# Expert combination matmuls taken in rounds of four slots instead of two

**Profile.** One profiled execution on the slowest core, in us unless ns is written; L12 is line 12 of the kernel. 1 busy time (PEld: TensorE's weight loads), 2 busy tenths in 40 slices (PEclk: granted clock), 3 DMA queues, 4 the chain that ended last, 5 costly groups with the idle time before them and its releaser, 6 DMA issues.

```text
span 3596.0 us, 35395 instructions
## 1 busy us (share of the span) xinstructions
PE 2660.2 (74%) x11810; PEld 1304.3 (36%) x11810; DVE 2376.3 (66%) x6243; ACT 413.4 (11%) x954; POOL 2384.7 (66%) x2118
## 2 busy tenths in 40 slices
PE   6758677788767797777777777687777777767666
PEld 5634223443434344442334323343344333313211
DVE  3585767777576776876477765777476766847642
ACT  1101100023100231111000110111000110000000
POOL 0145776667745777667766676667766776677876
PEclk8778878898888898999889999899998989887779
DMA  5577999999999999999999999999999999999999
GB/s 178 194 270 291 385 335 410 376 396 368 403 383 393 371 350 397 395 413 396 404 411 399 410 395 411 394 412 406 405 412 393 402 388 406 387 406 375 328 378 371
DMA packets 374617, 1348.47 MB, mean 375 GB/s; under 512 B 60962, under 2 KB 72418, under 8 KB 350370
## 3 DMA queue, kind: packets, MB, share of 16 engines
q0 software_dynamic: 304128, 1107.43, 79.2%
q1 hardware_dynamic: 70306, 238.77, 17.1%
HBM read 1339.73 MB, written 6.31 MB: 374 GB/s over the span
## 4 chain that ended last, share of the span: by engine, by line
POOL 32%; DMA 25%; PE 16%; DVE 13%; issue 12%; SPq 2%; ACT 1%; DVEq 0%; POOLq 0%; ACTq 0%
POOL u_ring L671 16%; POOL v_ring L682 16%; DMA v_ring<-down_rows,codesT 13%; DMA wbuf<-weights 7%; PE ps L772 6%; PE ps L727 5%; DMA u_ring<-up_rows,codes 4%; DVE u_ring L1540 3%; DVE arena L1510 2%; PE ps L949 1%; DVE idx L1510 1%; DVE top_c L1510 1%; DVE top_v L1510 1%; DVE vals L1510 1%; SPq L578 1%
## 5 line engine op out<-in xcount | busy, mean ns | idle before, releaser
L727 PE MATMUL ps<-v_ring,Z 128*32 128x512 f32 x4096 | 1309.4, 696 | 582.5 <-DMA v_ring<-down_rows,codesT 440.5
L1540 DVE CUSTOM_DVE_ANT_0 u_ring<-u_ring,xn 128x1024 f32<-128x1024 f32 x1056 | 1262.1, 1219 | 649.3 <-DMA u_ring<-up_rows,codes 648.8
L671 POOL DMA_INDIRECT u_ring<-up_rows,codes x1056 | 1215.3, 1151 | 696.5 <-issue 303.8
L682 POOL DMA_INDIRECT v_ring<-down_rows,codesT x1056 | 1168.2, 1106 | 499.6 <-issue 301.3
L727 PEld LDWEIGHTS ps<-v_ring,Z 128*32 128x32 f32 x4096 | 241.0, 119 | 1357.1 <-DMA v_ring<-down_rows,codesT 762.3
L772 PE MATMUL ps<-wbuf,xT 128*128 128x256 f32 (+2 forms) x1856 | 463.1, 411 | 122.5 <-DMA wbuf<-weights 93.7
L772 PEld LDWEIGHTS ps<-wbuf,xT 128*128 128x128 f32 (+1 forms) x1856 | 370.3, 207 | 242.4 <-DMA wbuf<-weights 91.7
L949 PEld LDWEIGHTS ps<-xT,wbuf 128*128 128x128 f32 x2304 | 289.0, 204 | 165.4 <-issue 114.0
L949 PE MATMUL ps<-xT,wbuf 128*128 128x128 f32 (+1 forms) x2304 | 313.2, 293 | 41.2 <-DMA wbuf<-weights 40.3
L1510 DVE MAX8 vals<-arena 128x8 f32<-128x128 f32 (+1 forms) x288 | 68.9, 280 | 112.5 <-ACT arena L1345 111.6
L905 PE MATMUL ps<-kT,qT 96*128 96x512 f32 (+3 forms) x192 | 84.0, 549 | 19.8 <-DVE nb L1514 16.6
(11 more groups left out here) (308 smaller groups left out, 2130.4 us busy)
## 6 DMA issues: line engine op xcount, KB each, us to landing
wbuf<-weights SPq DMA_DIRECT2D x188, 1024.0 KB, 8.2
u_ring<-up_rows,codes POOLq DMA_INDIRECT x1056, 9.4
v_ring<-down_rows,codesT POOLq DMA_INDIRECT x1056, 9.4
wbuf<-weights SPq DMA_DIRECT2D x9, 768.0 KB, 4.0
resid<-x_prompt SPq DMA_DIRECT2D x8, 512.0 KB, 6.8
table<-decay_in SPq DMA_DIRECT2D x8, 512.0 KB, 10.0
wbuf<-weights SPq DMA_DIRECT2D x8, 512.0 KB, 6.8
table<-ffn_w SPq DMA_DIRECT2D x8, 512.0 KB, 6.9
```

Source lines behind the costliest of these rows:

```text
L671: pool.indirect_dma_start(out=u_ring[:, i % U_RING, :], out_offset=None, in_=up_rows, in_offset=bass.IndirectOffsetOnAxis(ap=codes[:, t % ...
L682: pool.indirect_dma_start(out=v_ring[:, v % V_RING, :], out_offset=None, in_=down_rows, in_offset=bass.IndirectOffsetOnAxis(ap=codesT[:, t ...
L727: mm = pe.matmul(acc[32 * c:32 * c + 32, half, :], (Zs if t == TILES else Z)[:, at:at + GS], v_ring[:, v % V_RING, half * 512:(half + 1) * ...
L1540: dve.tensor_tensor_reduce(u, u, xn[:, t % 2], 1.0, 0.0, ALU.mult, ALU.add, dots[:, k:k + 1]).then_inc(dot_done, 1)
```

**Old kernel.**

- median of 3 runs: 3602.0 us (3597.76 to 3607.33)
- profiled execution, own time: 3597.76 us
- its span: 3596.0 us
- PE busy: 2660.2 us (74%)
- DVE busy: 2376.3 us (66%)
- GpSimd busy: 2384.7 us (66%)
- ACT busy: 413.4 us (11%)
- moved: 1348.47 MB, mean 375 GB/s
- mean granted TensorE clock: 0.874

**Reference program.**

```python
def peer_block(xb, w_peer_q, sub_keys1, sub_keys2, peer_u, peer_v):
    ...
    experts = e1 * PEER_KEYS + e2                       # n x 8 heads x 16
    g = jax.nn.softmax(vs, axis=-1).astype(xb.dtype)
    act = jax.nn.gelu(jnp.einsum('nd,nhkd->nhk', xb, peer_u[experts]), approximate=False)
    return jnp.einsum('nhk,nhkd->nd', g * act, peer_v[experts])
```

**Change tried.** A round of TensorE now takes four slots, one for each column group, where it took two: for the first 512 columns the four matmuls of groups 0 to 3, then the four of the second 512 columns, each of which counts up `v_done`. The order of the slots, the places in `Z`, the gathers and the ring of 9 are as they were. There are 8 rounds in a group in place of 16, so a pace point lets TensorE advance in multiples of four slots. ScalarE writes `Z` at slot 4 of the next group (it was 2), VectorE makes the coefficients at slot 2 (it was 1), and in tile 1 one slot moves between two pace points.

```diff
@@ -446,7 +446,7 @@
-        FRONTS[1] = [3, 3, 3, 3, 3, 8] + [2] * 6 + [1] * H + [2, 2] + [4, 3, 4, 3, 4, 4, 4, 4, 3, 4] + [2, 2, 2, 2, 1, 2]
+        FRONTS[1] = [3, 3, 3, 3, 4, 7] + [2] * 6 + [1] * H + [2, 2] + [4, 3, 4, 3, 4, 4, 4, 4, 3, 4] + [2, 2, 2, 2, 1, 2]
@@ -716,12 +716,11 @@
-                last = r >= 14 and g == (0 if t == TILES else GROUPS - 1)
+                last = r == 7 and g == (0 if t == TILES else GROUPS - 1)
                 for half in range(2):
-                    for j in range(2 * r, 2 * r + 2):
-                        c = j % 4
-                        v = t * SLOTS + g * GS + j
-                        at = (j if t == TILES else 8 * c + j // 4) * GS
+                    for c in range(4):
+                        v = t * SLOTS + g * GS + 4 * r + c
+                        at = (4 * r + c if t == TILES else 8 * c + r) * GS
                         if half == 0:
                             pe.wait_ge(v_in[v % V_RING], 16 * (v // V_RING + 1))
                         mm = pe.matmul(acc[32 * c:32 * c + 32, half, :], (Zs if t == TILES else Z)[:, at:at + GS],
@@ -1144,15 +1143,15 @@
             def rounds(done, upto):
-                for n in range(max(done - GS, 0) // 2, max(upto - GS, 0) // 2):
-                    v_round(n // 64, n // 16 % GROUPS, n % 16)
+                for n in range(max(done - GS, 0) // 4, max(upto - GS, 0) // 4):
+                    v_round(n // GS, n // 8 % GROUPS, n % 8)
...
-            for r in range(16):
+            for r in range(8):
                 v_round(TILES, 0, r)
@@ -1194,7 +1193,7 @@
-                    if at % GS == 2 and at > GS:
+                    if at % GS == 4 and at > GS:
                         make_Z(*divmod(at // GS - 1, GROUPS))
@@ -1543,7 +1542,7 @@
-                    if i % GS == 1 and i > GS:
+                    if i % GS == 2 and i > GS:
                         make_coefs(*divmod(i // GS - 1, GROUPS))
```

**Outcome.** New time over old: 1.0087, so slower.

The kernel after takes 3634.01 us (median; 3627.19 to 3640.57) against 3599.88 us before: ratio 1.0087, 95% interval 1.0065 to 1.0108. Its profiled span is 3630.8 us.

What follows compares the result with a forecast made beforehand. The prediction took DMA transfers to bound the kernel from about 308 us on. It summed 3602 - 15 (PE time) - 4 + 2 (coarser release at the end) to about 3585 us, range 3540 to 3632 us.

Steps and rivals of the forecast that it cites:

- the sum: Whole-kernel forecast: 3602 - 15 - 4 + 2, about 3585 us; the 2 us was for coarser release in the last 50 us.
- The saving of PE time: At PE's changed matmuls: four-wide rounds take 1.9 us, saving 0.66 us per four slots, 170 us over 256 rounds.
- 1.94 us beside 2.33 us: At PE's old rounds: four matmuls take 1.94 us, eight in two successive rounds 2.33 us, so neighbours already overlap across rounds.
- The step from PE's busy time to the end: From PE's 5% of the chain, 180 us: a quarter would be 45 us, full DMA engines give back perhaps a third, 15 us.
- The prediction's own premise: From about 308 us on, transfers hold the core: DMA engines busy for 0.92 to 1.02 of the stretches cited.
- The forecast of GpSimd's wait: At the v buffers: some of GpSimd's 198 us of waiting for PE to free them shrinks too.
- the rival: At the ring of nine: rows freed four at a time lengthen GpSimd's waits 20%, delaying u gathers; 3,640 us; slower had 0.29.

**Why the prediction was wrong.**

The prediction was 3585 us, range 3540 to 3632; measured were 3634 us against 3600 us before (ratio 1.0087).

1. **The main cause was not in the sum.** Each group of 32 slots is handed on in three steps: VectorE makes the coefficients, ScalarE writes them into the sparse matrix Z, and only then can TensorE (PE) start on the group. The change also moved VectorE's step from slot 1 to slot 2 of the next group; the prediction gave that line no term and no rival. It is the cause of most of the loss: with the changed kernel as it is but for tile 1's old pace table, the time was 3636.39 us (1.0101); with the coefficients also back at slot 1 it was 3611.39 us (1.0036). Three kernels with late coefficients gave 1.0087, 1.0098 and 1.0101, three with early ones 1.0013, 1.0025 and 1.0036, whatever their order of matmuls.

2. **How the slot costs.** VectorE works in order. At 12 of the 31 group turns of the prompt a pace point stands between slots 1 and 2 (with tile 1's old table), and the coefficients can then fall behind a piece of unrelated work. At one such turn, with only the place of the coefficients differing, gelu to Z took 12.5 us against 8.5 us, PE stood 17.16 us against 12.57 us, and GpSimd's next gather of v rows waited 7.13 us for a free buffer against 3.84 us; the 17 us behind the turn then moved 338 GB/s against 413 GB/s. In sum, ScalarE's wait for the coefficients was 177.8 us against 82.4 us and PE's for Z 182.1 us against 118.9 us. Where no such gap opens the DMA engines are full (1.03 of the stretch behind this turn with early coefficients, 0.90 with late ones), so a gap costs time: behind three such turns the way from one group's gelu to the next took 5 to 8 us longer. Part of that is made up elsewhere; the whole difference is 25 us.

3. **The saving of PE time was mis-sized, and put down to the wrong part of the change.** The prediction gave the four-wide order 0.66 us for every four slots, 170 us in all. It took eight rows of the trace for four slots; they are two, as each matmul has two rows (4096 for 1,024 slots of two matmuls). Four slots took 5.11 us before (1309.4 / 256), where it had 2.56, and 4.20 us after (1076.1 / 256). It also set 1.94 us beside 2.33 us: the first stands at a granted clock of 0.50, the second at 1.00. That the measured fall, 233 us, is of the same order as the 170 us is luck. Advancing by four slots in the old order gave 144 us of it (1309.4 to 1165.6); the four-wide order itself gave 72 us with early coefficients (1165.6 to 1093.3) and 54 us with late ones (1130.1 to 1076.1). That matmuls of different column groups overlap was right. The Trainium skill, "TensorEngine Tiling (Array Packing)", "Key Properties", says that different tiles can execute matmuls in parallel; the trace agrees, as behind a group turn two slots on two column groups took 3.63 us and four slots on four groups 3.64 us.

4. **The step from PE's busy time to the end failed.** It credited 15 us, a quarter of PE's share of the chain of waits and a third of that, and had no ground for either. With early coefficients, the four-wide order in place of the old order took 84 us from PE's busy time (2560.5 to 2476.8), gave 89 us more of waiting for v rows (454.6 to 543.7), and left the time within the intervals (1.0025 and 1.0013). The prediction's own premise, DMA engines busy for 1.00 to 1.02 of the stretches, already pointed to PE only waiting longer.

5. **The forecast of GpSimd's wait had the wrong sign, and the rival the wrong mechanism.** The 198 us of waiting for PE at the v gathers were to shrink; they became 311.0 us. The rival, a ring freed four at a time that ends at 3,640 us, came near the time by the wrong road. The old kernel advancing by four slots waits 292.1 us there and takes 3603.31 us (1.0013, no difference that can be measured), and with one v buffer fewer it waits 312.2 us and takes 3616.41 us (1.0036). So microseconds of that wait can't be carried over one for one. One turn suggests why: while PE stood, the gathers issued earlier kept the transfers at 409 to 411 GB/s, with the late coefficients and before the change. The changed kernel with its matmuls back in the old order stayed at 3634.27 us (1.0098).

6. **The clock is not the cause of most of the loss.** The mean granted clock fell from 0.874 to 0.815, but with early coefficients and a clock of 0.812 the changed kernel took 3611.39 us.

What stays open: a rest of 0.1 to 0.4% in the kernels with early coefficients. Advancing by four, the four-wide order and the lower clock may each have a part; the intervals overlap. That the later coefficients would hurt the two-wide kernel without units of four as well wasn't tried.

**What to carry to other kernels.**

Where one engine's small result releases another's next batch, ask what stands ahead of it in that engine's program order, not how many slots later it is: one index step can cross a piece of unrelated work. Count the rows of a trace against the program's own loops before they are priced; here one matmul was two rows. Price each line of a diff, also those that look like bookkeeping, before the one that the change is named for. Time taken from an engine that waits for saturated transfers becomes waiting, and the total of a queue's waits isn't a price: nearly the same waiting (292, 312 and 311 us) stood beside losses of 0.1%, 0.4% and 0.9%.

**What the runs showed of the hardware.**

Behind a group turn, what made these matmuls (32 output partitions, 512 moving columns) quicker was to have all four column groups in a batch, not their order in it. All at a granted clock of 0.50, eight rows on two groups took 3.63 us, sixteen rows on four groups in the four-wide order 3.64 us, and sixteen rows in the old order, one pair of groups after the other, 3.66 us. Over the whole kernel the four-wide order still took 54 to 72 us from their busy time; by what way isn't shown. Some 7 us behind the batch of 3.66 us, in which PE worked without a pause, the next sixteen rows took 1.94 us at a clock of 1.00. These are the two levels of the clock, 1.2 and 2.4 GHz, in the kernel with units of four and the old order (columns as in the stretches above):

```profile
2713.30:2716.80 3.50, 3.50 (x16) 0.59 (x16) 1.07 (x2) 0.00 (x0) 0.00 (x0) 0.50 1.02 406
...
2724.20:2726.00 1.80, 1.80 (x17) 0.41 (x16) 1.70 (x7) 0.38 (x1) 1.10 (x2) 1.00 0.90 305
```

The granted clock fell where PE stood still: it was 0.61 in the 18 us of the group turn of the kernel after in which PE worked 1.88 us, and 0.73 in the 15 us of that turn before, in which it worked 4.43 us.

```profile
2700.00:2718.00 18.00, 1.88 (x12) 0.57 (x16) 15.19 (x50) 2.83 (x9) 9.12 (x9) 0.61 1.03 411
```

```profile
2657.00:2672.00 15.00, 4.43 (x25) 2.17 (x23) 13.05 (x48) 2.56 (x8) 10.40 (x10) 0.73 1.02 409
```

The first row is of the kernel after, the second of before (length, busy us of PE, weight loads, VectorE, ScalarE and GpSimd, clock, DMA share, GB/s). In both the transfers ran on at 409 to 411 GB/s while PE stood still; only behind the turn of the kernel after did they fall to 353 GB/s.
